# Query and key norms by one square and a VectorE sum, output copied by VectorE, four attention groups as one chain of steps

### What is the reference?

```python
z = h @ w_in
q_a, k_a, v_a, q_r, ... = split(z)
q_a = rms_norm(q_a.reshape(b, L, 16, 128), q_norm)   # per head: x * rsqrt(mean(x*x) + eps) * g
k_a = rms_norm(k_a.reshape(b, L, 4, 128), k_norm)
q_use = rope_2d(q_a)                                  # latent tokens only
k_all = concat([ctx_k, rope_2d(k_a)])
v_all = concat([ctx_v, v_a])
s = einsum('bqkgd,bskd->bkgqs', q, k) * 128 ** -0.5   # 4 key heads, 4 query heads on each
p = softmax(s, axis=-1)
o_a = einsum('bkgqs,bskd->bqkgd', p, v)
# ... retention branch, gated merge, output projection, SwiGLU, residuals
```

### What does the change do?

The norm's square becomes one ScalarE instruction over the whole tile (into float32), in place of four with an accumulated sum each; VectorE then sums per head. The logarithm and exponential that make the reciprocal root are issued in a step of their own, three quarters through the next tile's projection. The attention output is copied out of PSUM by VectorE, not ScalarE. The four attention groups are one generator, so that no group is drained before the next. The end of a projection gets pauses between its last steps, in which attention steps are placed. One of the two buffers t2 is given up for the wider square.

```diff
-        sq = r("sq", 32.5, [128, 512], BF16)
+        sq = r("sq", 102, [128, 512], F32)
...
-        t2 = [r(f"t2{i}", 100 + 2 * i, [128, 512], F32) for i in range(2)]
+        t2 = r("t2", 100, [128, 512], F32)
...
@@ -630,13 +632,11 @@
             zc[0] += 1
             u, ub = ut[i % 4], utb[i % 4]
             p2 = (i // 2) % 2
-            for g in range(4):
-                gs = slice(g * 128, (g + 1) * 128)
-                ACT(sq[:, gs], bk[:, gs], AF.Square, [bkb], [sqb, ssqb[p2]], accum_out=ssq[:, p2, (i % 2) * 4 + g:(i % 2) * 4 + g + 1])
+            ACT(sq[:], bk[:], AF.Square, [bkb], [sqb])
             z3 = bk[:].rearrange("p (g d) -> p g d", g=4)
             u3 = u[:].rearrange("p (g d) -> p g d", g=4)
             if t < 8:
-                tt_, ttb = t2[i % 2], t2b[i % 2]
+                tt_, ttb = t2, t2b
                 TT(u3, z3, tab[:, 0, t, :].unsqueeze(1).to_broadcast([128, 4, 128]), ALU.mult, [bkb, tabb], [ub])
                 zv = bk[:].rearrange("p (g h q d) -> p g h q d", g=4, h=2, q=2)[:, :, :, ::-1, :]
                 ov = tt_[:].rearrange("p (g h q d) -> p g h q d", g=4, h=2, q=2)
...
@@ -647,18 +647,21 @@
                 TT(u[:], u[:], tt_[:], ALU.add, [ub, ttb], [ub])
             else:
                 TT(u3, z3, qkb[:, ni, :].unsqueeze(1).to_broadcast([128, 4, 128]), ALU.mult, [bkb, cb], [ub])
-            if i % 2 == 1:
-                ACT(rst[:, p2, :], ssq[:, p2, :], AF.Ln, [ssqb[p2]], [ssqb[p2]], scale=1.0 / 128, bias=EPS)
-                ACT(rst[:, p2, :], rst[:, p2, :], AF.Exp, [ssqb[p2]], [ssqb[p2]], scale=-0.5)
+            RSUM(ssq[:, p2, (i % 2) * 4:(i % 2) * 4 + 4], sq[:].rearrange("p (g d) -> p g d", g=4), [sqb], [ssqb[p2]])
             return i
+
+        def z_rstd(i):
+            p2 = (i // 2) % 2
+            ACT(rst[:, p2, :], ssq[:, p2, :], AF.Ln, [ssqb[p2]], [rstb[p2]], scale=1.0 / 128, bias=EPS)
+            ACT(rst[:, p2, :], rst[:, p2, :], AF.Exp, [rstb[p2]], [rstb[p2]], scale=-0.5)
 
         def z_scale(i, t, kout):
             p2 = (i // 2) % 2
             rv = rst[:, p2, (i % 2) * 4:(i % 2) * 4 + 4].unsqueeze(2).to_broadcast([128, 4, 128])
             u3 = ut[i % 4][:].rearrange("p (g d) -> p g d", g=4)
-            TT(qb[i % 4][:].rearrange("p (g d) -> p g d", g=4), u3, rv, ALU.mult, [utb[i % 4], ssqb[p2]], [qbb[i % 4]])
+            TT(qb[i % 4][:].rearrange("p (g d) -> p g d", g=4), u3, rv, ALU.mult, [utb[i % 4], rstb[p2]], [qbb[i % 4]])
             if kout and t >= 8:
-                TT(u3, u3, rv, ALU.mult, [utb[i % 4], ssqb[p2]], [utb[i % 4]])
+                TT(u3, u3, rv, ALU.mult, [utb[i % 4], rstb[p2]], [utb[i % 4]])
                 DMA("sp", nk_d[(t - 8) * 128:(t - 7) * 128, :], ut[i % 4][:], utsem[i % 4], [utb[i % 4]], [], is_out=True)
 
         def z_trans(i, t, bank, dstT, dstTb):
...
@@ -689,11 +692,17 @@
                             z_trans(scaled[0], scaled[1], pool_bank(banks), dstT, dstTb)
                             scaled = None
                             yield 0.45
+                        if k0 + 2 * step == 16 and ready is not None and t % 2 == 0:
+                            z_rstd(ready[0])
+                            rated = True
                     release(bk)
                 if scaled is not None and t % 2 == 1:
                     z_trans(scaled[0], scaled[1], pool_bank(banks), dstT, dstTb)
                     scaled = None
                 if ready is not None and t % 2 == 0:
+                    if not rated:
+                        z_rstd(ready[0])
+                    rated = False
                     for a in range(2):
                         z_scale(ready[0] + a, ready[1] + a, kout)
                     scaled, ready = ready, None
...
@@ -704,10 +713,12 @@
                 if t in mods and len(modq):
                     mod_step(pool_bank(banks), 4)
                     yield 0.8
-            yield 0.0
+            yield 1.2
+            z_rstd(ready[0])
+            yield 1.0
             for a in range(2):
                 z_scale(ready[0] + a, ready[1] + a, kout)
-            yield 0.0
+            yield 1.0
             z_trans(ready[0], ready[1], pool_bank(banks), dstT, dstTb)
             yield 0.45
 
...
@@ -797,15 +808,16 @@
         uc = [0]
         pti = [0]
 
-        def attn_gen(g):
-            qt, qtb = qT[g % 2], qTb[g % 2]
+        def attn_gen():
+
             units = []
-            for hl in range(4):
-                for qi in range(2):
-                    ents = [("S", hl, qi, kt) for kt in list(range(8)) + list(range(12, 16))]
-                    if qi == 0:
-                        ents += [("P", hl, 0, j) for j in range(2)]
-                    units.append(ents)
+            for g in range(4):
+                for hl in range(4):
+                    for qi in range(2):
+                        ents = [("S", g, hl, qi, kt) for kt in list(range(8)) + list(range(12, 16))]
+                        if qi == 0:
+                            ents += [("P", g, hl, 0, j) for j in range(2)]
+                        units.append(ents)
             steps = []
             slot_of = []
             for u, ents in enumerate(units):
...
@@ -857,7 +870,7 @@
                     tpv = tb_[:].bitcast(BF16)
                     for i in range(4):
                         TRP(tpv[:, i * 128:(i + 1) * 128], ob_[:, i, :], identb[:], [obb_, cb], [tbb])
-                    CPA(oS[un % 2][:], tpv[:, 0:512], [tbb], [oSb[un % 2]])
+                    CPV(oS[un % 2][:], tpv[:, 0:512], [tbb], [oSb[un % 2]])
                     DMA("sp", oas_d[4 * g + hl, :, blk * 512:(blk + 1) * 512], oS[un % 2][:], oSsem[un % 2], [oSb[un % 2]], [oasb[4 * g + hl][blk]])
                 yield ("out", out)
 
...
@@ -1002,23 +1015,28 @@
                     mod_step(pool_bank([5, 6, 7]), 4)
                     yield 0.8
 
+
+        attn = attn_gen()
         for g in range(4):
             if g < 3:
                 fill = proj_gen(qpairs[g + 1], range(NT), qtab, qtabb, 0, qT[(g + 1) % 2], qTb[(g + 1) % 2], [5, 6, 7],
                                 mods=(0, 1, 3, 5, 6, 8, 10), step=4)
-                ft = 12 * 3.46 + 6 * 0.45 + 7 * 0.8
+                ft = 12 * 3.46 + 6 * 0.45 + 7 * 0.8 + 3.2
             else:
                 fill = v01()
                 ft = 2 * 20.9 + 1.6
-            weave(attn_gen(g), 104.0, fill, ft)
+            if g < 3:
+                weave(itertools.islice(attn, 96 if g == 0 else 104), 96 if g == 0 else 104, fill, ft)
+            else:
+                weave(attn, 104 + 8, fill, ft)
             if g < 2:
                 qpairs[g + 2] = wpair("w_in", win_idx(512 * (g + 2)), 2 - 2 * (g % 2))
...
```

More of the change, by code:

```diff
@@ L1 @@
+import itertools
 import math
@@ L555, in build @@
         pTb = [Buf() for _ in range(NPT)]
-        utb, t2b, qbb, osbb, oSb = ([Buf() for _ in range(n)] for n in (4, 2, 4, 2, 2))
-        ssqb, rcpb = [Buf(), Buf()], [Buf(), Buf()]
+        utb, qbb, osbb, oSb = ([Buf() for _ in range(n)] for n in (4, 4, 2, 2))
+        t2b = Buf()
+        ssqb, rstb, rcpb = [Buf(), Buf()], [Buf(), Buf()], [Buf(), Buf()]
         oSsem = [K.dsem(f"oS{i}") for i in range(2)]
@@ L563, in build @@
         K.inherit(flat(kTb) + vb, xb[0:4])
-        K.inherit(utb + t2b, xnb[0:2])
+        K.inherit(utb + [t2b], xnb[0:2])
         kpair = wpair("w_in", win_idx(2048), 7)
@@ L675, in proj_gen @@
         def proj_gen(pair, tiles, tab, tabb, ni, dstT, dstTb, banks, kout=False, pre=0, mods=(), step=4):
-            ready, scaled = None, None
+            ready, rated, scaled = None, False, None
             for t in tiles:
@@ L818, in emit_score @@
             def emit_score(ix):
-                u, (kind, hl, qi, kt) = steps[ix]
+                u, (kind, g, hl, qi, kt) = steps[ix]
+                qt, qtb = qT[g % 2], qTb[g % 2]
                 bk, bkb = pbk[ix % 3], pbb[ix % 3]
@@ L828, in emit_score, with quad_items @@
                            True, True, [kTb[g][kk]] + qtb[hl][8 + 2 * s:10 + 2 * s], [bkb])
-            def quad_items(hl, blk, kts, slots):
+            def quad_items(g, hl, blk, kts, slots):
                 un = uc[0]
@@ L905, in attn_gen @@
                 sl = slot_of[ix - ne:ix]
-                hl, qi = ents[0][1], ents[0][2]
+                g, hl, qi = ents[0][1:4]
                 kts = list(range(8)) + list(range(12, 16))
-                new = list(quad_items(hl, qi, lambda i: kts, sl[0:12]))
+                new = list(quad_items(g, hl, qi, lambda i: kts, sl[0:12]))
                 if qi == 0:
-                    new += list(quad_items(hl, 2, lambda i: [8 + 2 * (i // 2) + j for j in range(2)], sl[12:14]))
+                    new += list(quad_items(g, hl, 2, lambda i: [8 + 2 * (i // 2) + j for j in range(2)], sl[12:14]))
                 pvq.extend(new)
@@ L1018, in build @@
         att = flat(kTb) + vb + flat(qTb[1])
-        wk_ = utb + t2b + qbb + osbb + oSb
+        wk_ = utb + [t2b, sqb] + qbb + osbb + oSb
         K.inherit(or0b, flat(kTb))
```

(2 more changed lines are left out.)

### Where does the old version spend its time?

One profiled execution on the slowest core, in us unless ns is written; L12 is line 12 of the kernel. 1 busy time (PEld: TensorE's weight loads), 2 busy tenths in 40 slices (PEclk: granted clock), 3 DMA queues, 4 the chain that ended last, 5 costly groups with the idle time before them and its releaser, 6 DMA issues.

```text
span 3829.9 us, 52488 instructions; the slowest of 8 cores (3813.6 to 3829.9 us)
## 1 busy us (share of the span) xinstructions
PE 3429.5 (90%) x19697; PEld 1747.4 (46%) x19697; DVE 1054.0 (28%) x2533; ACT 800.8 (21%) x1918; POOL 222.7 (6%) x417
## 2 busy tenths in 40 slices
PE   1587877789799999899999999899998999989997
PEld 1243545465366565444444444444443444434443
DVE  1343232312566665313122113110021110210112
ACT  3233555554222222001011111100010000100000
POOL 0000000000000000000000000000000000000000
PEclk9898888899999999999999999999999999999998
DMA  9865424323233235899989998998889988899886
GB/s 202 154 129 100 87 56 87 67 51 65 47 67 59 50 64 110 175 161 200 197 159 189 201 177 149 223 163 152 148 152 212 163 152 148 152 219 163 152 148 134
DMA packets 99352, 525.32 MB, mean 137 GB/s; under 512 B 11744, under 2 KB 35232, under 8 KB 39968
## 3 DMA queue, kind: packets, MB, share of 16 engines
q0 software_dynamic: 61392, 422.60, 64.7%
q1 hardware_dynamic: 37712, 99.37, 8.1%
HBM read 902.53 MB, written 41.98 MB: 247 GB/s over the span
## 4 chain that ended last, share of the span: by engine, by line
PE 76%; DMA 14%; DVE 3%; ACT 3%; issue 3%; DVEq 0%; another core or an unknown queue 0%; ACTq 0%; POOL 0%; SPq 0%; POOLq 0%
PE pbk L295 75%; DMA sb_wsl<-w_in 3%; DMA sb_wsl<-w_u 3%; DMA sb_xsl<-x 2%; DMA sb_wsl<-w_out 2%; DMA sb_wsl<-w_mod 2%; ACT sb_sq L304 2%; DMA sb_wsl<-w_g 2%; PE pbk L298 1%; ACT sb_pT L302 1%; DMA sb_wsl<-w_br 1%; DVE sb_nw L313 1%; DVE sb_ont L310 0%; DVE sb_nw L316 0%; DVE sb_nw L308 0%
## 5 line engine op out<-in xcount | busy, mean ns | idle before, releaser
L295 PE MATMUL pbk<-sb_hT,sb_wsl 128*128 128x512 bf16 x7296 | 1618.4, 383 | 51.0 <-DMA sb_wsl<-w_u 20.4
L295 PEld LDWEIGHTS pbk<-sb_hT,sb_wsl 128*128 128x128 bf16 x7296 | 715.4, 99 | 917.0 <-issue 94.9
L295 PE MATMUL pbk<-sb_wsl,sb_hT 128*128 128x256 bf16 (+1 forms) x2688 | 496.9, 336 | 38.9 <-ACT sb_hT L302 11.7
L295 PE MATMUL pbk<-sb_wsl,sb_hid 128*128 128x512 bf16 x2112 | 456.3, 379 | 0.0
L295 PEld LDWEIGHTS pbk<-sb_wsl,sb_hT 128*128 128x128 bf16 x2688 | 264.8, 102 | 182.0 <-issue 80.7
L295 PEld LDWEIGHTS pbk<-sb_wsl,sb_hid 128*128 128x128 bf16 x2112 | 206.7, 98 | 249.2
L313 DVE TENSOR_TENSOR sb_hid<-pbk,sb_su 128x512 bf16<-128x512 f32 x132 | 91.1, 691 | 815.0 <-PE pbk L295 815.0
L302 ACT ACTIVATE sb_su<-pbk 128x512 bf16<-128x512 f32 x132 | 78.8, 597 | 806.3 <-PE pbk L295 806.3
L302 ACT ACTIVATE sb_pT<-pbk 128x512 bf16<-128x512 f32 x416 | 224.3, 601 | 90.7 <-PE pbk L295 90.5
L295 PE MATMUL pbk<-sb_qT,sb_kT 128*128 128x512 bf16 (+1 forms) x448 | 170.3, 402 | 72.7 <-ACT sb_pT L302 71.7
L313 DVE TENSOR_TENSOR sb_tB<-pbk,sb_bcg 128x512 f32<-128x512 f32 x96 | 66.1, 689 | 508.7 <-PE pbk L295 508.7
(11 more groups left out here) (137 smaller groups left out, 2097.6 us busy)
## 6 DMA issues: line engine op xcount, KB each, us to landing
sb_wsl<-w_in POOLq DMA_DIRECT2D x84, 1024.0 KB, 12.9
sb_wsl<-w_g POOLq DMA_DIRECT2D x66, 1024.0 KB, 10.6
sb_wsl<-w_u POOLq DMA_DIRECT2D x66, 1024.0 KB, 10.3
sb_wsl<-w_d POOLq DMA_DIRECT2D x60, 1024.0 KB, 10.1
sb_wsl<-w_mod POOLq DMA_DIRECT2D x48, 1024.0 KB, 10.1
sb_wsl<-w_ba POOLq DMA_DIRECT2D x24, 1024.0 KB, 14.1
sb_wsl<-w_br POOLq DMA_DIRECT2D x24, 1024.0 KB, 15.0
sb_wsl<-w_out POOLq DMA_DIRECT2D x24, 1024.0 KB, 12.4
```

Source lines behind the costliest of these rows:

```text
L295: K.op("pe", lambda: nc.tensor.matmul(out, lhsT=lhsT, rhs=rhs, start=start, stop=stop), reads, writes)
```

### How long did it take before?

| | before |
|---|---|
| time, median of 3 runs | 3829.09 us (3825.6 to 4125.67) |
| profiled execution: time, span of the slowest core | 3830.98 us, 3829.9 us |
| TensorE busy, share of the span | 90% |
| VectorE busy, ScalarE busy | 28%, 21% |
| chain that ended last, TensorE share | 76% |
| chain that ended last, DMA share | 14% |
| stretch 500 to 700 us: TensorE, ScalarE, VectorE busy | 158.5, 106.2, 59.7 of 200 us |

### What did the forecast say?

The prediction took TensorE to bound the attention groups with a query projection, interrupted by ScalarE. It summed 50 us of waits, 27 us of clock and 8 us from pauses and undrained groups: 3829 - 85 = 3744 us, range 3700 to 3800 us.

### Faster or slower?

The edit saved 2.3% of the run time.

The changed kernel took 3733.39, 3735.65 and 3741.45 us where the kernel before took 3825.6 to 3829.09 us: a ratio of 0.9765 with a 95% interval of 0.9743 to 0.9787, about 90 us.

A forecast was written before the change was run, and what follows sets the result against it.

The forecast's parts named there:

- Squares of 1.9 us become one pass of about 0.59 us: On ScalarE, per projected tile in attention groups with a query projection: 1.3 us less for each of 36 tiles, 47 us.
- Waits for exponentials fall by 50 of 74.9 us: In those attention groups, TensorE's 41 waits for an exponential to free a score bank, 74.9 us, would shrink by 50 us.
- The two thirds: The share credited as gain, 50 us, of the 74.9 us that TensorE waited for exponentials.
- 8 us from the end of a projection and the undrained groups: Pauses at a projection's end and undrained groups would take 8 of 13.2 us that TensorE waited for scaled queries.
- 27 us from the clock: Over 460 us of attention with projection, fewer breaks should give back granted clock: 55 us possible, 27 us credited.
- crediting half: Of 55 us that a granted clock risen from 0.85 to 1.00 could give back, only 27 us were counted.
- ScalarE is not the bound, so its busy time is not credited: Squares (47 us) and output copies (26 us) leave ScalarE in attention, but only TensorE's waits count as gain.
- The strongest way to a slower kernel: VectorE's longer burst: In attention, VectorE delays normalisation, holds shared banks and t2, so TensorE waits: about 3850 us; slower by over 2% 0.03.

### Why was the prediction right?

The forecast was 3744 us, faster by over 2%; the kernel took 3733 to 3741 us, 2.35% less than before (2.1 to 2.6%). The gain lies in the attention stretch, from the first exponential of attention to the last: 572.1 us before and 471.7 us after on the slowest cores, 564.2 and 467.1 us in the mean of the eight cores.

The main cause is the length of the burst with which the norm holds ScalarE. A projected tile's four accumulating squares and, on every second tile, the two steps of the root held it for 1.8 to 2.3 us while attention needed exponentials; now one square holds it for 0.6 us. With that one square issued three times in a row and all else of the change kept, the kernel took 3820.2 us against 3826.7 us before: nearly all of the gain went. With the same added ScalarE work placed apart, two passes per tile between attention steps, it kept the whole gain (0.9755 of the kernel before, the change itself 0.9765). The burst costs time twice: TensorE stands while it lasts, and its matmuls take longer at the lower granted clock. In the mean of the eight cores the change took TensorE's waits in the attention stretch from 115.2 to 59.8 us, and its busy time there from 447.8 to 406.5 us.

Point by point:

- *Squares of 1.9 us become one pass of about 0.59 us.* Right: it measured 0.597 us, against 0.278 + 0.194 us for each of four before. The Trainium skill, page "ScalarE: Activation LUTs", section "What ACT_TABLE_LOAD costs", gives an instruction with immediate scale and bias 186 ns plus 0.833 ns per element of each partition. By that the estimate is 293 ns for 128 columns and 612 ns for 512, and four short instructions pay the fixed part four times; the trace's 278 and 597 ns agree to about 5%.
- *Waits for exponentials fall by 50 of 74.9 us.* Too high: they fell by 38.5 us, to 36.4. The two thirds had no reason given. There are as many as before; each is 0.85 us in the mean, not 1.8. In the tile read from the timeline, TensorE still stands until the first exponential behind the square has ended.
- *8 us from the end of a projection and the undrained groups.* Too low: the wait for the scaled queries alone went from 13.2 to 2.6 us. All of TensorE's waits for VectorE in the attention stretch (scaled queries, rotation, reciprocal, normalised output) fell from 33.5 to 15.0 us, which the sum had mostly left out. With each group drained again before the next, and all else of the change kept, the stretch was 12.6 us longer.
- *27 us from the clock.* This term was mis-sized, it was too low. The attention stretch shrank by 100.4 us; the waits of all kinds that the profile lists for TensorE there fell from 113.4 to 64.1 us, and TensorE's busy time there, for the same matmuls, from 458.4 to 404.2 us. So the matmuls gave back about 54 us on these cores, and 41 us in the mean of the eight (447.8 to 406.5), where the sum had 27. I put this down to matmuls that run at the full clock (2.4 GHz) rather than half of it: the granted clock between 500 and 700 us went from 0.85 to 0.98 (0.87 to 0.98 in the mean of the eight), where crediting half had meant about 0.92.
- *ScalarE is not the bound, so its busy time is not credited.* Right, and shown: 45 us of added ScalarE work, spread out, cost 1.6 us in the stretch. It is not quite true of the output copies: with them alone back on ScalarE the stretch grew by 12.7 us, of which only 3.4 us are waits for exponentials (39.8 against 36.4); nearly all the rest is TensorE's busy time, 416.1 us against 404.2 for the same matmuls. Unlike the added work, a copy has to wait for TensorE's transposes: ScalarE stood 57.8 us in all before 41 of the 48 copies for that. Whether this is why copies cost time and the added passes did not was not tested.
- *The strongest way to a slower kernel: VectorE's longer burst.* It did not come. VectorE is busy 94.6 of 200 us in place of 59.7, but it begins on each tile earlier, as its wait for the squares went from 129.3 to 60.2 us, and TensorE's waits for it fell.

The mechanism was right, but that the total came so near is in part luck, since errors offset each other: the waits for exponentials were put 11.5 us too high, the clock and the waits for VectorE too low. In all 85 us were forecast, and 90 us gained in the time. The slowest core is not the same one in the two profiled executions, and the 100.4 us of the stretch are a little too much for that: in the mean of the eight cores it gained 97.1 us, the first exponential started 3 us later, and from the last exponential to the end the kernels took the same (2932.8 and 2933.5 us).

What stays open: the later root and the pauses at the projection's end were only tried together with the one square. With the one square, VectorE's sum, the root and the pauses, but groups drained and copies on ScalarE as before, the stretch was 501.4 us, 70.7 us less than before.

### What carries over to other kernels?

Where a second stage is woven into one that hands work from TensorE to ScalarE and back, look at the longest piece for which the second stage holds ScalarE, not at its busy share. Cut it short or place the pieces apart; here 45 us of extra work placed apart cost 1.6 us of the attention stretch, and 43 us of it in a row behind each tile's first square (72 passes of 0.6 us) cost 74 us. And count a break's price twice, as a wait and as the slower matmuls behind it. In the mean of the eight cores the change took 55 us from the waits and 41 us from the matmuls; but a second square in a row cost 22.7 us of waits and only 8.7 us of slower matmuls, a third 22.3 and 26.4 us.

### What did the runs show of the hardware?

- The clock's cost is not in proportion to the breaks. With waits for exponentials of 36.4, 59.5 and 80.2 us in all (one, two and three squares), the granted clock from 500 to 700 us was 0.98, 0.96 and 0.88, and the time of the attention stretch beyond these waits grew by 6.5 and then by 23.3 us. TensorE's busy time there, in the mean of eight cores, grew by 8.7 and then by 26.4 us. A single break does not settle it: in the run with three squares the next score matmul took 0.38 us after one wait of 2.20 us and 0.58 us after another:

```profile
519.45 0.38 PE L296 MATMUL pbk<-sb_qT,sb_kT 128*128 128x512 bf16 x1 [2.20 <-ACT sb_pT L303]
...
566.73 0.58 PE L296 MATMUL pbk<-sb_qT,sb_kT 128*128 128x512 bf16 x1 [2.20 <-ACT sb_pT L303]
```

- VectorE copies a 128x512 bf16 tile out of PSUM in 0.420 us, ScalarE in 0.586 us.
- Three squares in a row that write the same tile took 1.98 us, while four exponentials of that size took 2.06 us right behind them. The kernel makes each of these squares wait for the one before it, by a semaphore, because they write the same tile; the exponentials write different tiles and overlap (four of 0.597 us would be 2.39 us). That this wait is the whole difference was not tested.

```profile
505.72 1.98 ACT L303 ACTIVATE sb_sq<-pbk 128x512 f32<-128x512 f32 x3 [2.35 <-PE pbk L296]
507.59 2.06 ACT L303 ACTIVATE sb_pT<-pbk 128x512 bf16<-128x512 f32 x4
```
